# Hybrid gMLP and sliding-window trunk on 8 cores: post-norm gain loaded at the last scores, a shorter Newton step, and one output piece finished on GpSimd

**Trace summary.** How to read it: one execution, slowest core, us unless ns; L and a number is a source line. 1 busy time by engine, 2 the same in 40 slices (tenths; PEclk the granted TensorE clock), 3 DMA queues, 4 the chain that set the end, 5 groups by cost and what they waited for, 6 DMA issues and landing times.

```text
span 213.4 us, 2742 instructions; the slowest of 8 cores (211.0 to 213.4 us)
## 1 busy us (share of the span) xinstructions
PE 200.8 (94%) x1006; PEld 167.4 (78%) x1006; DVE 144.5 (68%) x262; ACT 115.6 (54%) x215; POOL 54.2 (25%) x58
## 2 busy tenths in 40 slices
PE   7599999999999989998999999999999989999980
PEld 6488888888888858876878788888888768888880
DVE  0568946827799997899977996939644547271524
ACT  4256776427999449892894662585415452321120
POOL 1030001052000880299419805538000000000000
PEclk9799999999999999999999999999999999999996
DMA  5999999998100650000680003882039602223202
GB/s 118 264 319 272 360 313 312 304 204 271 44 0 10 181 206 0 0 3 0 122 271 5 0 2 89 186 218 101 0 80 251 144 20 95 101 98 98 101 0 98
DMA packets 12685, 28.06 MB, mean 132 GB/s; under 512 B 1360, under 2 KB 1776, under 8 KB 12672
## 3 DMA queue, kind: packets, MB, share of 16 engines
q1 hardware_dynamic: 11808, 25.39, 41.2%
q0 software_dynamic: 720, 2.17, 4.0%
q10 hardware_dynamic: 144, 0.33, 0.4%
HBM read 25.26 MB, written 2.62 MB: 131 GB/s over the span
## 4 chain that ended last, share of the span: by engine, by line
PE 69%; DVE 13%; DMA 7%; ACT 5%; POOL 3%; issue 1%; SPq 0%; DVEq 0%
PE wide L385 16%; PE proj_b L385 14%; PE proj_a L385 13%; PE wide L423 8%; PE pv L426 4%; DMA ring_raw<-in_w_out 4%; PE proj_a L423 3%; PE wide L426 3%; DMA wq_raw<-in_w_in 3%; DVE ring L873 3%; PE pv L522 2%; POOL probs_t L338 2%; DVE v_act L1014 1%; PE wide L487 1%; ACT probs L685 1%; ACT ring L607 1%
## 5 line engine op out<-in xcount | busy, mean ns | idle before, releaser
L385 PE MATMUL wide<-ring,yt 128*128 128x512 f32 (+1 forms) x216 | 44.9, 367 | 1.1 <-DVE ring L873 1.1
L385 PEld LDWEIGHTS wide<-ring,yt 128*128 128x128 f32 x216 | 37.2, 189 | 8.0 <-DVE ring L873 1.5
L873 DVE TENSOR_TENSOR ring<-ring_raw,ring 128x1024 fp32r<-128x1024 f32 x24 | 29.9, 1272 | 8.5 <-ACT ring L607 8.4
L385 PE MATMUL proj_b<-ring,xt 128*128 128x512 f32 x144 | 35.3, 393 | 0.0
L385 PE MATMUL proj_a<-ring,xt 128*128 128x512 f32 x144 | 35.1, 393 | 0.0
L607 ACT ACTIVATE ring<-ring_raw 128x1024 fp32r<-128x1024 f32 x24 | 24.8, 1055 | 11.7 <-DMA ring_raw<-in_w_out 9.3
L385 PEld LDWEIGHTS proj_b<-ring,xt 128*128 128x128 f32 x144 | 26.6, 188 | 5.3
L385 PEld LDWEIGHTS proj_a<-ring,xt 128*128 128x128 f32 x144 | 26.6, 188 | 5.3
L333 POOL TENSOR_SCALAR_AFFINE_SELECT probs_t<-probs_t 128x512 fp32r<-128x512 f32 x16 | 13.3, 831 | 41.4 <-ACT probs_t L607 41.4
L423 PE MATMUL wide<-xt,wq 128*128 128x512 f32 x72 | 21.5, 406 | 2.2 <-DVE wq L859 2.2
L730 ACT ACTIVATE squares_out<-wide 128x512 f32<-128x512 f32 (+1 forms) x9 | 4.9, 548 | 27.1 <-PE wide L385 27.1
(11 more groups left out here) (138 smaller groups left out, 316.0 us busy)
## 6 DMA issues: line engine op xcount, KB each, us to landing
ring_raw<-in_w_in SPq DMA_DIRECT2D x16, 512.0 KB, 6.6
ring_raw<-in_w_out SPq DMA_DIRECT2D x8, 512.0 KB, 5.5
xs<-in_x_rows SPq DMA_DIRECT2D x6, 512.0 KB, 6.4
wq_raw<-in_w_in SPq DMA_DIRECT2D x7, 384.0 KB, 10.3
xt_raw<-in_x_turned SPq DMA_DIRECT2D x7, 320.0 KB, 9.7
out<-xs SPq DMA_DIRECT2D x7, 256.0 KB, 2.0
zb_t<-in_x_rows SPq DMA_DIRECT2D x2, 512.0 KB, 16.1
u_act<-in_x_rows SPq DMA_DIRECT2D x1, 512.0 KB, 16.5
```

What stands on the lines that cost most here:

```text
L385: ins = pe.matmul(target, stationary(part), moving(w), start=(first and part == 0 and w == 0), stop=(last and part == 1))
L873: dve.tensor_tensor(ring_part(ring, g, i, 1), ring_part(ring_raw, g, i, 1), ring_part(ring, g, i, 0).bitcast(F32), ALU.subtract).then_inc( ...
```

**Old kernel.**

| what | value |
|---|---|
| measured, median of 3 | 216.87 us (216.77 to 217.98) |
| profiled execution: its time, span of its slowest core (core 2) | 215.1 us, 213.4 us |
| spans of the 8 cores | 211.0 to 213.4 us |
| busy: PE, DVE, ACT, POOL | 94%, 68%, 54%, 25% |
| chain that ended last: PE, DVE, DMA, ACT, POOL | 69%, 13%, 7%, 5%, 3% |
| of the chain, "DMA ring_raw<-in_w_out" | 4% |
| idle of PE behind a late half of w_out: cores 1, 2, 3, 5, 6 | 0.6, 1.1, 1.4, 0.8, 0.9 us |
| last product ends; span ends (core 2) | 207.3 us; 213.4 us |

**Task.**

```python
def rms_norm(x, g):
    y = x * lax.rsqrt(jnp.mean(x * x, axis=-1, keepdims=True) + NORM_EPS)
    return y * g

def hybrid_layer(x, pre_g, w_in, ln_g, ln_b, w_s, b_s, sinks, rel_bias, w_out, post_g):
    h = rms_norm(x, pre_g)
    a_uv, a_z, q, k, v, b_z = split(h @ w_in)          # 1024 -> 2816 columns
    u, vv = split(gelu(a_uv))
    y_a = chunked_spatial_gating(u, vv, ln_g, ln_b, w_s, b_s) * silu(a_z)
    y_b = sliding_window_sink_attention(q, k, v, sinks, rel_bias) * silu(b_z)
    y = concatenate([y_a, y_b]) @ w_out                # 1024 -> 1024
    return x + rms_norm(y, post_g)                     # what the change acts on
```

**Patch.** Three edits. The tile of post_g no longer lies over `xt`; it lies over `q_stack`, which the scores alone read, and SyncE issues its load after the last pair of ZA and behind a wait for the last scores. GpSimd multiplies it by -0.5 after the last masks, before the gating of attention. With that factor in the gain, the Newton step needs three small VectorE operations in place of four: root r, then n = r * r * s, then (n - 3) * r. And of block 3 the middle piece (256 columns) is scaled and added by GpSimd in two operations and stored from ScalarE's queue, while VectorE does the pieces of 512 and of the last 256 columns.

```diff
-        post_gain = sb(over, "post_gain", [P, D])          # was over xt
...
         probs_t = sb(ctx, "probs_t", [P, 2, 2, H, P], F32R)
+        over = ExitStack()
+        post_gain = sb(over, "post_gain", [P, D])
+        over.close()
         q_stack = sb(ctx, "q_stack", [P, H, P], F32R)
...
+        POOL_CHUNK = len(OUT_CHUNKS) - 2
...
             for g, i in SPLITS:
                 load_pair(g, i)
+                if (g, i) == (ZA, PAIRS - 1):
+                    sp.wait_ge(scored, 2 * OWN)
+                    sp.dma_start(post_gain[:, :], post_g[0].partition_broadcast(P)).then_inc(post_gain_in, 16)
...
-            sp.wait_ge(w_used, PAIRS * (ZA + 1))
-            sp.dma_start(post_gain[:, :], post_g[0].partition_broadcast(P)).then_inc(post_gain_in, 16)
             for o, (t, a, e) in enumerate(OUT_CHUNKS):
-                sp.wait_ge(out_set, o + 1)
+                if o == POOL_CHUNK:
+                    continue
+                sp.wait_ge(out_set, o + 1 if o < POOL_CHUNK else o)
...
+            def halve_gain():
+                pool.wait_ge(post_gain_in, 16)
+                pool.tensor_scalar(post_gain[:, :], post_gain[:, :], -0.5, None, ALU.mult).then_inc(post_gain_set, 1)
+
+            def finish_piece():
+                t, a, e = OUT_CHUNKS[POOL_CHUNK]
+                pool.wait_ge(xs_in[t % 2], 16 * (t // 2 + 1))
+                pool.wait_ge(y_gained_set, POOL_CHUNK + 1)
+                pool.wait_ge(rstd_y_set, OWN)
+                pool.tensor_scalar(y_gained[:, t % 2, a:e], y_gained[:, t % 2, a:e], rstd_y, None,
+                                   ALU.mult).then_inc(piece_scaled, 1)
+                pool.wait_ge(piece_scaled, 1)
+                pool.tensor_tensor(xs[:, t % 2, a:e], y_gained[:, t % 2, a:e], xs[:, t % 2, a:e],
+                                   ALU.add).then_inc(piece_set, 1)
...
             mask_probs(3)
+            halve_gain()
             for n in range(OWN):
                 gate_b(n)
+            finish_piece()
...
+            t, a, e = OUT_CHUNKS[POOL_CHUNK]               # ScalarE, at its end
+            act.wait_ge(piece_set, 1)
+            act.dma_start(out[t, :, a:e], xs[:, t % 2, a:e]).then_inc(piece_stored, 16)
...
-                link(dve.reciprocal(rstd_y, root_y[:, t:t + 1]))
+                link(dve.reciprocal(root_y[:, t:t + 1], root_y[:, t:t + 1]))
                 dve.wait_ge(sum_sq_set, t + 1)
-                link(dve.scalar_tensor_tensor(out=newton_y, in0=rstd_y, scalar=rstd_y, in1=sum_sq_y, op0=ALU.mult,
-                                              op1=ALU.mult))
-                link(dve.tensor_scalar(newton_y, newton_y, -0.5, 1.5, ALU.mult, ALU.add))
-                link(dve.tensor_tensor(rstd_y, rstd_y, newton_y, ALU.mult))
+                link(dve.scalar_tensor_tensor(out=newton_y, in0=root_y[:, t:t + 1], scalar=root_y[:, t:t + 1],
+                                              in1=sum_sq_y, op0=ALU.mult, op1=ALU.mult))
+                dve.scalar_tensor_tensor(out=rstd_y, in0=newton_y, scalar=-3.0, in1=root_y[:, t:t + 1], op0=ALU.add,
+                                         op1=ALU.mult).then_inc(rstd_y_set, 1)
+                dve.wait_ge(rstd_y_set, t + 1)
...
-                for _, a, e in pieces:
-                    dve.scalar_tensor_tensor(out=xs[:, t % 2, a:e], in0=y_gained[:, t % 2, a:e], scalar=rstd_y,
-                                             in1=xs[:, t % 2, a:e], op0=ALU.mult, op1=ALU.add).then_inc(out_set, 1)
+                for o, a, e in pieces:
+                    if o != POOL_CHUNK:
+                        dve.scalar_tensor_tensor(...).then_inc(out_set, 1)          # as before
```

More of the change, by code:

```diff
@@ L205, in build @@
         part_sq_set, sum_sq_set, root_set, dve_steps = (sem(s) for s in ("part_sq_set", "sum_sq_set", "root_set", "dve_steps"))
+        post_gain_set, rstd_y_set, piece_scaled, piece_set, piece_stored = (sem(s) for s in (
+            "post_gain_set", "rstd_y_set", "piece_scaled", "piece_set", "piece_stored"))
         w_rows = w_in[0].rearrange("(k p) c -> p k c", p=P)
@@ L295, in _ @@
             for j in range(2):
-                sp.wait_ge(out_stored[j], 16 * len([c for c in OUT_CHUNKS if c[0] % 2 == j]))
+                sp.wait_ge(out_stored[j], 16 * len([o for o, c in enumerate(OUT_CHUNKS) if c[0] % 2 == j and o != POOL_CHUNK]))
+            sp.wait_ge(piece_stored, 16)
         @block.gpsimd
@@ L1048, in gain_y @@
                 if o == 0:
-                    dve.wait_ge(post_gain_in, 16)
+                    dve.wait_ge(post_gain_set, 1)
                 dve.wait_ge(y_squared, o + 1)
@@ L1076, in finish @@
                 dve.wait_ge(root_set, t + 1)
-                link(dve.reciprocal(rstd_y, root_y[:, t:t + 1]))
+                link(dve.reciprocal(root_y[:, t:t + 1], root_y[:, t:t + 1]))
                 dve.wait_ge(sum_sq_set, t + 1)
-                link(dve.scalar_tensor_tensor(out=newton_y, in0=rstd_y, scalar=rstd_y, in1=sum_sq_y, op0=ALU.mult,
-                                              op1=ALU.mult))
-                link(dve.tensor_scalar(newton_y, newton_y, -0.5, 1.5, ALU.mult, ALU.add))
-                link(dve.tensor_tensor(rstd_y, rstd_y, newton_y, ALU.mult))
+                link(dve.scalar_tensor_tensor(out=newton_y, in0=root_y[:, t:t + 1], scalar=root_y[:, t:t + 1],
[3 more added lines that the diff above has]
+                dve.wait_ge(rstd_y_set, t + 1)
                 dve.wait_ge(xs_in[t % 2], 16 * (t // 2 + 1))
                 dve.wait_ge(y_gained_set, last + 1)
-                for _, a, e in pieces:
-                    dve.scalar_tensor_tensor(out=xs[:, t % 2, a:e], in0=y_gained[:, t % 2, a:e], scalar=rstd_y,
-                                             in1=xs[:, t % 2, a:e], op0=ALU.mult, op1=ALU.add).then_inc(out_set, 1)
+                for o, a, e in pieces:
+                    if o != POOL_CHUNK:
+                        dve.scalar_tensor_tensor(out=xs[:, t % 2, a:e], in0=y_gained[:, t % 2, a:e], scalar=rstd_y,
+                                                 in1=xs[:, t % 2, a:e], op0=ALU.mult, op1=ALU.add).then_inc(out_set, 1)
             dve.wait_ge(gain_in, 16)
```

**Estimate beforehand.** TensorE was taken to bound the first output chunks, with everything on the path at the end. 1.1 us there plus 0.3 at the tail made 1.4, so 216.87 becomes 215.5 us, range 214.6 to 216.8.

**After the run.** The kernel now needs 0.65% less time.

The changed kernel takes 215.01 us (median of 19 runs, 214.31 to 216.00); beside it, the kernel before took 216.60 us (19 runs, 215.27 to 218.29). The ratio is 0.9935, with a 95% interval of 0.9916 to 0.9955: about 1.4 us faster by the ratio (1.6 by the medians), and 215.01 lies inside the forecast range.

A forecast was written before the change was run, and what follows sets the result against it.

The forecast's parts named there:

- the last pair of w_out landing late: First output chunks: w_out's last pair reaches ScalarE only at 169.31 us, TensorE idles 1.13 us; moving post_g's load saves about 1.1.
- The size of the earlier landing: At the first output chunks, the last pair of w_out should land some 2 us sooner once the post_g load is moved.
- The mechanism: The post_g load (10.2 us) and the w_out pairs (5.7 us median) share the DMA engines; moved, it leaves them to w_out.
- GpSimd's multiplication of the gain by -0.5: Before the gating of attention: falls into a stretch where GpSimd waited 5.5 us for the gate, and costs nothing.
- The shorter Newton step: At the end: one small Newton operation leaves, 0.15 us and its link, about 0.2 us saved.
- GpSimd's piece at the tail: At the end: 256 columns on GpSimd beside VectorE take 1.4 to 1.5 us against 1.54 before; gives 0 to 0.2.
- the scaling by itself: In GpSimd's 256-column piece at the end: the scaling takes perhaps 0.4 to 0.5 us.
- the contention: At the end: GpSimd and VectorE slow each other; named only in the slower case, where the piece takes 2.7 us.
- the way to the other side: w_out lands as late as before, GpSimd's piece takes 2.7 us, its store leaves 1.2 us later: 218.0 us; no separate chance.
- The addition: In GpSimd's 256-column piece at the end: about 0.8 us, taken from its 512-column product of 1.6 us.
- 1.1 from the stretch: At the first output chunks: TensorE's idle time behind the last w_out pair goes, about 1.1 us on the slowest core.
- 0.3 from the tail: At the end: the Newton operation's about 0.2 us and the split's 0 to 0.2 us together give about 0.3.

**Why the prediction was right in its sum and wrong at the tail.**

**The main cause, the last pair of w_out landing late, was right.** The forecast said that the load of post_g, issued beside the last loads of w_out (the output weights, which come in pairs of tiles of 512 KB), delayed them, and that moving it would take away TensorE's 1.1 us of idle time. From the first to the last output product the kernel before took 46.09 us on the mean core and the changed one 45.05, 1.04 us less; TensorE's idle time behind the weights' buffers (0.3 to 1.4 us on seven of the eight cores before) is 0 on all. With the load moved alone, and nothing else changed, this stretch took 44.98 us and the kernel ran at 0.9948 (0.9917 to 0.998) of the time before. With a second load of post_g, into a tile that nothing reads, issued at the old place, the full change ran at 1.0017 (0.9981 to 1.0052) in place of 0.9935. So the place of this one 512 KB load is the gain.

**The size of the earlier landing was a little too high.** Forecast were some 2 us; the split of the last pair (the operation that makes it ready for TensorE) began 8.15 us after the first output product before, 6.93 after the change and 6.62 with the load moved alone: 1.2 to 1.5 us sooner. It did not matter, as the stretch depends only on what exceeds some 7.0 us.

**The mechanism was half right.** That the two loads collide was right; the step that failed is that they do so by sharing the core's own DMA engines. A copy of 512 KB from SBUF, issued at the same place on the same queue, left the last split at 6.77 us and the stretch at 44.94 (means of cores 4 to 7, one execution each, in different sessions), where the load from device memory gave 7.71 and 45.73. So it is the reading of device memory that collides, not the bytes on this core's engines. The packets agree: on the core that was slowest before, packets of the last pair of w_out, 84 ns in the median, had taken up to 2.2 us before the first packet of its own post_g load began. The Trainium skill, "DMA: Bandwidth & Descriptors", section "Queues, rings and completion order", says that each DMA engine consumes the descriptors of one ring in ring order. The copy from SBUF, issued behind w_out, agrees with that (6.77 us, no delay). With the load from device memory, issued behind w_out just the same, w_out is late (7.71 us), so the order in the ring does not by itself keep the earlier load's data on time. Whether the short thing is the memory that eight cores read at once, or the 128 reads of one 4 KB row, stays open; a plain 512 KB read at that place was not tried.

**GpSimd's multiplication of the gain by -0.5 cost nothing, as forecast.** It took 2.78 us, in a wait of 5.5 us that shrank to 3.45; from the start of the last attention products to the first output product both kernels take 23.19 us. The early load landed in 3.7 to 4.5 us over the cores, in place of 8.2 to 10.2.

**The shorter Newton step was right.** One small VectorE operation less was to give 0.2 us; from the last product to VectorE's first output piece the time fell from 1.83 to 1.64 us.

**The step that missed by most is GpSimd's piece at the tail.** The 256 output columns that GpSimd finishes were forecast to take 1.4 to 1.5 us beside VectorE's 1.15, and so to give 0 to 0.2. From the start of its scaling to the end of its addition the piece took 2.2 us (1.38 for the scaling, 0.72 for the addition), and VectorE's 256-column piece grew from 0.48 to 0.70 us. The last store is issued 4.37 us after the last product; before it was 3.90, and with all three last pieces on VectorE, the rest of the change kept, 3.72. The piece costs 0.65 us up to the last issue and some 0.5 us to the end of the span, and more than eats the Newton step's gain. Two terms were mis-sized: the scaling by itself (0.92 us, measured with VectorE's pieces held until GpSimd was done, against an assumed 0.4 to 0.5) and the contention (another 0.46 us, for which the sum had nothing, though the forecast named it as the way to the other side, with 2.7 us for the piece). The addition was right (0.8 forecast, 0.72 measured). The Trainium skill, "SBUF — State Buffer", section "Who interferes with whom", says that a VectorE instruction with two SBUF inputs contends with a GpSimd instruction that reads SBUF, and that the pair of ports that they share is an exclusive lock. The traces agree with the first: VectorE's piece of 512 columns started 0.16 us before GpSimd's scaling and kept its 0.75 us, and the scaling behind it took 0.46 us more than alone. A lock held for a whole instruction they do not show: VectorE's next piece started 0.51 us behind the scaling, at 209.20 us on core 0, and was done at 209.90, while the scaling ran on to 210.07.

**Why the sum still came out.** Forecast: 1.1 from the stretch and 0.3 from the tail. Measured on the mean core: 1.04 from the stretch and -0.23 from the tail, so 0.8; measured for the whole kernel, whose time the slowest core sets, 1.4 (1.0 to 1.8 by the interval). The difference of 0.6 is not explained. It would fit that the wait differed between cores and the slowest one had it in full (its stretch before was 1.4 us over 44.94), but no run isolates this, and the two profiled executions do not show it: their slowest cores span 213.4 and 213.3 us, as the one after reached its first output product 0.76 us later. Part of the agreement is luck.

**What to carry to other kernels.**

A load that nothing awaits can still cost: read where TensorE's rare waits lie, and what else was reading memory just before. Small constants belong in a stretch where the trace shows the queue empty, and a tile whose last reader is early gives the place for it. And before a piece of a serial tail goes to a second engine, take that engine's time for the same kind of operation and size, and add for both engines what they lose to each other; here the split of 1024 columns cost 0.65 us up to the last store, where it was meant to save.

**What the runs showed of the hardware.**

- The same 512 KB load landed in 3.7 to 4.5 us on an empty queue and in 8.2 to 10.2 us when issued 0.4 us behind the last load of w_out.
- A high busy share of the DMA engines did not mean many bytes: on one core before, the 16 engines were busy for 96% of a stretch of 2 us in which they moved 98 GB/s; on a core of the kernel with the copy from SBUF, 95% went with 295 GB/s.
- GpSimd's scaling of 128x256 float32 by a per-partition value (one input tile) took 0.92 us with VectorE idle, longer than its addition of two tiles of that size (0.72 us).
- The two engines' contention was lopsided by order of start: VectorE's first operation was unchanged (0.75 us), GpSimd's scaling grew from 0.92 to 1.38 us, VectorE's next from 0.48 to 0.70, and GpSimd's addition, which ran when VectorE was done, stayed at 0.72.
